# Projections cut into contraction steps between the attention steps of a one-core encoder layer

## The chip, the cores and the metric

The kernel runs on one core of a Trainium2 chip. The metric is the device time of one execution in microseconds (us). Five engines work beside each other: PE (TensorE, the matmuls), DVE (VectorE), ACT (ScalarE), POOL (GpSimd) and SP (SyncE, which issues nearly all DMAs here). They meet at semaphores only.

## The reference

One layer of a hybrid encoder, for 1024 prompt rows and 32 sample rows (1056 together):

```python
u = rmsnorm(h, g_attn)
qa, ka, va, logf, qb, kb, vb = project(u, w_in, b_forget)
oa = fox_prompt(qa, ka, va, logf)                 # 8 heads x 64, causal, decay in the logits
ob = swa_prompt(qb, kb, vb, rel_bias, sinks)      # 8 query heads, 2 kv heads, window 128
mixed = jnp.concatenate([rmsnorm(oa, g_out_a), rmsnorm(ob, g_out_b)], axis=-1)
h = h + mixed @ w_out
u = rmsnorm(h, g_ffn)
return h + (jax.nn.silu(u @ w_gate) * (u @ w_up)) @ w_down
```

Group A ("fox") is attention with a forget term over all earlier rows, and over 256 cached rows for the sample. Group B ("window") sees its own chunk of 64 rows and the two before. All products are float32.

## The kernel before, in words

Every float32 product is three matmuls of rounded parts: high by high, high by low, low by high (`product`, L444). A tensor's high part is made by an ACT copy with rounding, its low part by a subtraction on DVE or POOL.

The orders of all engines are written out by hand, in five stages.

- **Norm and forget gate** (up to 50 us): the rows are normed and turned into `u_hi`, `u_lo`.
- **Projections ahead of the attention** ("pre").
- **Window stage**: 18 units (two halves of the heads by nine row tiles), steps s = 0 to 19. A unit has one or two score blocks.
- **Fox stage**: 4 pairs of heads, each with 15 units of up to 512 queries by 128 keys, steps v = -9 to 61. The nine steps below 0 are a lead in which only the row minima of pair 0 and the projections of pair 1 run. Pair i has v = 15 i to 15 i + 14; j below is v modulo 15.
- **Output product, feed-forward and final norm** (from about 622 us): the change leaves them as they are, apart from where the first four tiles of the attention's output are read.

A projection of 128 columns of `w_in` (18 of them, `NW`) is done in three **chunks** of 384, 384 and 288 rows. One chunk is 8 contraction steps of 3 matmuls, so 24 matmuls; 54 chunks in all. In the kernel before a chunk is one **task** of `make_tasks` (L112), and so are the transposes: `otw` and `otx` (attention output back to rows), `amw` and `amx` (row minima to columns), `fk`, `fv`, `sk`, `sv`, `fc`, `ck` (keys, values, caches), `bias`, `negc`. Task n writes PSUM bank n % 2 (banks 0 and 1) and waits until ACT and DVE have emptied task n - 2 (L467).

PSUM banks: 0 and 1 tasks, 2 and 3 scores (one pair for all steps), 4 and 5 row minima, 6 and 7 values.

A window step s on PE: scores of block one, `window_minima(s+1)` (L533), tasks (`otw` of unit s-2 and perhaps a chunk), scores of block two, task `amw` of unit s+1, values of unit s-1. The minima go through DVE (L1364) and POOL (`window_offsets`, L1665: three small operations, the last at L1680) before PE can turn them (L506), and ACT copies them to `am_w` (L955). The scores take them in by a last matmul (L569). Then DVE adds the bias (L1376), ACT takes the exponential twice (L997, L998), POOL subtracts (L1662).

A fox step v on PE: `fox_scores(v)` (L618; lines 633, 639, 645), `fox_minima` (L592; lines 604, 613) of a later pair, tasks, `fox_values(v-1)` (L648), more tasks. ACT takes two exponentials for each of two heads (L1024, L1025), POOL makes the low part (L1710), and the values wait for it. `fox_scores(v)` waits until ACT has read the scores of v - 1 (`x_e`, L625).

The high parts of weights are made by ACT (L865), the low parts by POOL (L1647), for `w_in` and, in steps v = 42 to 49, for the eight blocks of `w_out` (`wo_lo`).

Chunks stand in 13 of the first 17 window steps, in the lead, in v = 2 to 4 and in nine steps each of pairs 1 and 2; the last pair (v = 45 to 59) has none.

## Time and profile before

| | us |
|---|---|
| median of three runs | 1565.09 |
| lowest, highest | 1561.29, 1565.28 |
| profiled execution | 1560.49 |
| its span | 1558.6 |
| PE busy in it | 1439.6 (92%) |
| DVE, ACT, POOL busy | 566.6, 475.5, 229.3 |
| mean granted TensorE clock | 0.952 of full speed |

A busy PE is not a PE at its peak: a matmul's recorded time contains its way through the array, so that two matmuls that start 0.17 us apart are both shown as 0.33 us long. What a stretch costs is read from the starts. The page's line of 40 slices shows the granted clock below full speed nearly everywhere in the first 16 slices (39 us each), and hardly ever behind them.

### The profile page before, as it was taken

How to read it: one execution, taken by the hardware profiler on the slowest of the kernel's cores; microseconds unless marked ns; L12 is line 12 of the kernel's file. 1: busy time of each engine (PE TensorE's matmuls, PEld its weight loads, DVE VectorE, ACT ScalarE, POOL GpSimd, SP SyncE). 2: the span in 40 equal slices, each digit the busy share in tenths (PEclk: the TensorE clock that was granted, in tenths of full speed). 3: DMA queues.
4: the chain of work that ended last, by engine and by line, in shares of the span. 5: the costliest groups of instructions: out<-in, count | busy, mean ns of one | idle time of the engine just before them, and what ended most of it. 6: DMA issues, size and time to landing. Idle time of an engine off the chain costs nothing.

```text
span 1558.6 us, 23321 instructions
## 1 busy us (share of the span) xinstructions
PE 1439.6 (92%) x9041; PEld 1322.6 (85%) x9041; DVE 566.6 (36%) x1366; ACT 475.5 (31%) x1044; POOL 229.3 (15%) x325
## 2 busy tenths in 40 slices
PE   5889889887999977999999999999999999999996
PEld 3778778775878755887999989998999899999996
DVE  6224453224132231454333251524243333334155
ACT  5224454245454475243321211111212111111103
POOL 2014444044343383000000000000000000000000
PEclk8999999888998977999999999999999999999998
DMA  7611111211112033111321202121111111120002
GB/s 186 106 31 51 31 39 46 77 52 53 62 45 74 15 109 126 49 40 58 95 55 41 68 16 67 34 62 42 41 41 41 42 41 41 41 68 14 28 1 111
DMA packets 104689, 87.41 MB, mean 56 GB/s; under 512 B 14336, under 2 KB 95328, under 8 KB 104072
## 3 DMA queue, kind: packets, MB, share of 16 engines
q1 hardware_dynamic: 104584, 85.91, 19.3%
q8 instruction: 79, 1.29, 0.3%
q14 instruction: 26, 0.21, 0.0%
HBM read 71.10 MB, written 14.89 MB: 55 GB/s over the span
## 4 chain that ended last, share of the span: by engine, by line
PE 84%; ACT 5%; DVE 3%; issue 3%; POOL 3%; DMA 2%; SPq 0%; DVEq 0%; ACTq 0%; POOLq 0%
PE ps L445 26%; PE ps L446 24%; PE ps L447 24%; PE ps L633 2%; PE ps L748 2%; ACT ph_x L1024 1%; ACT sp_x L1025 1%; DMA cb<-c_scratch 1%; POOL wo_lo L1647 1%; PE ps L645 1%; DMA out<-raw 1%; PE ps L564 1%; POOL pl_w L1662 1%; PE ps L604 1%; DMA out<-outb 0%
## 5 line engine op out<-in xcount | busy, mean ns | idle before, releaser
L1561 DVE TENSOR_TENSOR outs<-outs,ps 128x384 f32<-128x384 f32 (+1 forms) x264 | 134.5, 510 | 112.2 <-PE ps L447 111.6
L1546 DVE TENSOR_TENSOR gu<-ps,sg 128x384 f32<-128x384 f32 (+1 forms) x66 | 34.6, 524 | 253.7 <-PE ps L447 253.7
L1710 POOL TENSOR_TENSOR pl_x<-sp_x,ph_x 128x512 fp32r<-128x512 f32 (+5 forms) x120 | 100.8, 854 | 136.4 <-ACT sp_x L1025 135.2
L1183 ACT ACTIVATE h_hi<-gu 128x384 fp32r<-128x384 f32 (+1 forms) x66 | 32.9, 499 | 225.0 <-DVE gu L1546 225.0
L445 PE MATMUL ps<-f_hi,ff0hi 128*128 128x384 f32 (+1 forms) x264 | 87.2, 330 | 8.8 <-issue 5.8
L446 PE MATMUL ps<-f_lo,ff0hi 128*128 128x384 f32 (+1 forms) x264 | 86.8, 329 | 1.0 <-issue 1.0
L1177 ACT ACTIVATE sg<-ps 128x384 f32<-128x384 f32 (+1 forms) x66 | 30.5, 465 | 184.8 <-PE ps L447 184.8
L447 PE MATMUL ps<-f_hi,ff0lo 128*128 128x384 f32 (+1 forms) x264 | 86.3, 327 | 0.0
L445 PE MATMUL ps<-f_hi,ff1hi 128*128 128x384 f32 (+1 forms) x264 | 85.6, 324 | 0.0
L445 PE MATMUL ps<-f_hi,ff3hi 128*128 128x384 f32 (+1 forms) x264 | 85.6, 324 | 0.0
L445 PE MATMUL ps<-f_hi,ff2hi 128*128 128x384 f32 (+1 forms) x264 | 85.6, 324 | 0.0
L446 PE MATMUL ps<-f_lo,ff1hi 128*128 128x384 f32 (+1 forms) x264 | 85.2, 323 | 0.0
L446 PE MATMUL ps<-f_lo,ff2hi 128*128 128x384 f32 (+1 forms) x264 | 85.2, 323 | 0.0
L446 PE MATMUL ps<-f_lo,ff3hi 128*128 128x384 f32 (+1 forms) x264 | 85.2, 323 | 0.0
L447 PE MATMUL ps<-f_hi,ff1lo 128*128 128x384 f32 (+1 forms) x264 | 85.1, 322 | 0.0
L447 PE MATMUL ps<-f_hi,ff2lo 128*128 128x384 f32 (+1 forms) x264 | 85.1, 322 | 0.0
L447 PE MATMUL ps<-f_hi,ff3lo 128*128 128x384 f32 (+1 forms) x264 | 85.1, 322 | 0.0
L1024 ACT ACTIVATE ph_x<-ps,negc 128x512 fp32r<-128x512 f32 (+5 forms) x120 | 62.7, 523 | 72.9 <-PE ps L645 72.9
L445 PE MATMUL ps<-h_hi,ff4hi 128*128 128x384 f32 (+1 forms) x240 | 82.7, 345 | 0.9 <-DVE outs L1565 0.5
L445 PE MATMUL ps<-h_hi,ff5hi 128*128 128x384 f32 (+1 forms) x240 | 78.0, 325 | 0.0
L446 PE MATMUL ps<-h_lo,ff4hi 128*128 128x384 f32 (+1 forms) x240 | 77.5, 323 | 0.0
L447 PE MATMUL ps<-h_hi,ff4lo 128*128 128x384 f32 (+1 forms) x240 | 77.4, 323 | 0.0
(287 smaller groups left out, 3851.5 us busy)
## 6 DMA issues: line engine op xcount, KB each, us to landing
raw<-in_w_gate SPq DMA_DIRECT2D x22, 512.0 KB, 5.5
raw<-in_w_up SPq DMA_DIRECT2D x22, 512.0 KB, 5.1
raw<-in_w_down SPq DMA_DIRECT2D x22, 512.0 KB, 4.1
raw<-in_w_in SPq DMA_DIRECT2D x14, 512.0 KB, 4.1
cb<-c_scratch SPq DMA_DIRECT2D x4, 1312.0 KB, 7.2
xt<-in_x_prompt SPq DMA_DIRECT2D x8, 512.0 KB, 4.4
out<-outb SPq DMA_DIRECT2D x16, 256.0 KB, 2.6
raw<-in_w_out SPq DMA_DIRECT2D x8, 512.0 KB, 3.9
```

What stands on the lines that cost most here:

```text
L445: pe.matmul(out, wh, xh, start=start, stop=False)
L446: pe.matmul(out, wh, xl, start=False, stop=False)
L447: return pe.matmul(out, wl, xh, start=False, stop=stop)
L564: pe.matmul(ps[0:rows, 2 + kv, 0:2 * m].rearrange("p (x q) -> p x q", x=2), keys[hs, k0:k0 + rows], queries[half][hs, :, q], start=(part = ...
L633: pe.matmul(ps[0:rows, 2 + h, 0:n], keys[i % 2][hs, k0:k0 + rows], queries[i % 2][hs, q], start=(part == 0), stop=False)
L748: mm = pe.transpose(ps[:, banks[j], k * m:(k + 1) * m], src[0:m, (4 * j + k) * P:(4 * j + k + 1) * P], ident[0:m, 0:m])
L1024: act.activation(ph_x[2 * (v % 2) + h][0:rows, 0:n], ps[0:rows, 2 + h, 0:n], ACT.Exp, bias=decay, scale=-1.0)
L1177: act.activation(sg[c][:, 0:n], bank(c, n), ACT.Silu).then_inc(S["g_sg"], 1)
L1183: act.activation(h_hi[par][:, f, c0:c0 + n], gu[(f + c) % 2][:, 0:n], ACT.Copy).then_inc(S["g_hi"], 1)
L1546: dve.tensor_tensor(gu[(f + c) % 2][:, 0:n], bank(3 + c, n), sg[c][:, 0:n], ALU.mult)\
L1561: add = dve.tensor_tensor(y, y, bank(6 + o % 2, whole * P).rearrange("p (t m) -> p t m", t=whole), ALU.add)
L1710: pool.tensor_tensor(pl_x[at][0:rows, 0:n], sp_x[at][0:rows, 0:n], ph_x[at][0:rows, 0:n].bitcast(F32), ALU.subtract).then_inc(S["x_pl"], 1)
```

## The change

1. The chunks are no tasks any more. The 54 chunks are one row of 432 contraction steps; `FILL_W` gives each window step 5 or 6 of them, `FILL_X` each fox step 5 in the lead, 2 or 3 in pair 0, 4 to 6 in pairs 1 and 2, none in pair 3. They have banks 0 and 1 and semaphores (`pr_pe`, `pr_act`, `pr_dve`) to themselves.
2. Transposes and row minima now share banks 4 and 5: a transpose takes one, minima take both, and each waits (`bank_free`) until what was in its bank before has been emptied.
3. `window_minima` and `window_offsets` run two units ahead instead of one, and `amw` stands before the minima in its step.
4. In the last pair (from v = 46) the scores alternate between banks 2, 3 and 0, 1.
5. The low parts of `w_out` are made by DVE, in steps v = 46 to 53, no longer by POOL.
6. Rows 0 to 511 of the attention's output are loaded into `oq`, over the projections of pair 2, at step v = 51; before, tile 0 was loaded at v = 50 and tiles 1 to 3 behind the last values. `groups_norm(0)` runs in step v = 59.
7. The `fv` tasks of pair 0 stand at v = -6 instead of -9, and the order ahead of the window stage is regrouped.

```diff
+FILL_W = {s: n for s, n in enumerate((5, 5, 5, 5, 6, 6, 6, 5, 5, 5, 5, 5, 5, 5, 5, 6, 6, 6, 6, 6))}
+FILL_X = {v: 5 for v in range(-LEAD, 0)}
+FILL_X.update(enumerate((3, 2, 3, 2, 3, 3, 3, 3, 3, 2, 3, 2, 3, 2, 2)))
+for _i in range(1, PAIRS - 1):
+    FILL_X.update((NFU * _i + _j, _n) for _j, _n in enumerate((5, 5, 5, 6, 6, 5, 4, 4, 4, 4, 4, 5, 5, 5, 5)))
...
+    def task(place, kind, *args):
+        n = len(tasks)
+        tasks.append((kind, args))
+        b = 1 - held[-1][1][-1] if held else 0
+        held.append((("task", n), (b,)))
+        add(place, "task", n)
+
+    def minima(place, kind, *args):
+        held.append(((kind, *args), (0, 1)))
+        add(place, kind, *args)
...
     for s in range(NWU + 2):
         if s >= 2:
-            add(("w", s, 0), "otw", s - 2)
...
+            task(("w", s, 0), "otw", s - 2)
         if s + 1 < NWU:
-            add(("w", s, 1), "amw", s + 1)
+            task(("w", s, 0), "amw", s + 1)
+        if pending:
+            turned(("w", s), True)
+        project(("w", s, 1), FILL_W[s] // 2)
+        if s + 2 < NWU:
+            minima(("w", s, 1), "mw", s + 2)
+        project(("w", s, 2), FILL_W[s] - FILL_W[s] // 2)
...
+        n = FILL_X.get(v, 0)
+        project(("x", v, 1), n // 2 if v >= 0 else n)
+        if seg_at(v):
+            minima(("x", v, 1), "mx", *seg_at(v))
+        if v >= 0:
+            project(("x", v, 2), n - n // 2)
...
-OUT_SPLITS = NX - NFU - 3
+OUT_SPLITS = NX - NFU + 1
...
+        def score_bank(v):
+
+            return 0 if v > NX - NFU and v % 2 == 0 else 2
...
+            def fill(x, k0, k1):
+
+                w, c = divmod(x, 3)
+                if k0 == 0:
+                    pe.wait_ge(S["cw_lo"], w + 2)
+                    if x >= 2:
+                        pe.wait_ge(S["pr_act"], x - 1)
+                        pe.wait_ge(S["pr_dve"], lo_done(x - 2))
+                mm = project_steps(c, *cw[w % 2], x % 2, k0, k1)
+                if k1 == KB:
+                    mm.then_inc(S["pr_pe"], 1)
...
                 if s < NWU:
                     window_scores(WB0[s])
-                if s + 1 < NWU:
-                    window_minima(s + 1)
-                tasks("w", s, 0)
+                items("w", s, 0)
+                items("w", s, 1)
                 if s < NWU and WB0[s + 1] - WB0[s] == 2:
                     window_scores(WB0[s] + 1)
-                tasks("w", s, 1)
+                items("w", s, 2)
                 if 1 <= s <= NWU:
                     window_values(s - 1)
...
+                if 0 <= v - OUT_SPLITS < KB:
+                    k = v - OUT_SPLITS
+                    split_lo(SPLIT_OUT + k, raw2d[k % 3], wo_hi[:, k, :], wo_lo[:, k, :])
```

The first place is window step s = 5 on PE, which had no chunk before. `qw` and `ks` are scores, `am_w` their minima, the pair `ks_hi,qw_hi` in one row is the minima of a later unit, `ot_w` the output transposes, `tm_w` the transposes of minima. Before:

```order
577 L564 MATMUL ps<-qw_hi_147,ks_hi 128x256 x2
...
580 L569 MATMUL ps<-am_w_167,minus 128x256 x2
581 L549 MATMUL ps<-ks_hi,qw_hi_147 128x256 x4
582 L518 MATMUL ps<-ident,ot_w_170 128x128 x2
583 L518 MATMUL ps<-ident,ot_w_171 128x128 x2
584 L564 MATMUL ps<-qw_hi_147,ks_hi 128x256 x2
...
588 L506 MATMUL ps<-ident,tm_w_168 128x128 x2
```

And of the changed kernel, where three contraction steps (rows 567 to 575) stand ahead of the minima and three more behind row 580:

```order
560 L651 MATMUL ps<-qw_hi_147,ks_hi 128x256 x2
...
563 L656 MATMUL ps<-am_w_167,minus 128x256 x2
564 L609 MATMUL ps<-ident,ot_w_170 128x128 x2
565 L609 MATMUL ps<-ident,ot_w_171 128x128 x2
566 L597 MATMUL ps<-ident,tm_w_168 128x128 x2
567 L530 MATMUL ps<-u_hi,cw1hi 128x384
568 L531 MATMUL ps<-u_lo,cw1hi 128x384
569 L532 MATMUL ps<-u_hi,cw1lo 128x384
...
576 L636 MATMUL ps<-ks_hi,qw_hi_147 128x256 x4
577 L651 MATMUL ps<-qw_hi_147,ks_hi 128x256 x2
```

The transposes of the minima moved from behind the second scores to ahead of the first contraction steps, and the minima behind both; they now wait for the copy of those transposes out of bank 5.

The second place is fox step v = 7 on PE. Before:

```order
1499 L633 MATMUL ps<-q_hi_139,k_hi_141 128x512 x2
...
1502 L645 MATMUL ps<-am_x_152,minus 128x512 x2
1503 L604 MATMUL ps<-k_hi_145,q_hi_143 128x256 x2
1504 L613 MATMUL ps<-mask_l_51,mask_r_53 128x128 x2
1505 L613 MATMUL ps<-mask_l_52,mask_r_54 128x128 x2
1506 L445 MATMUL ps<-ph_x_99,vw_hi 128x512
```

Of the changed kernel:

```order
1439 L723 MATMUL ps<-q_hi_139,k_hi_141 128x512 x2
...
1442 L735 MATMUL ps<-am_x_152,minus 128x512 x2
1443 L530 MATMUL ps<-u_hi,cw1hi 128x384
1444 L531 MATMUL ps<-u_lo,cw1hi 128x384
1445 L532 MATMUL ps<-u_hi,cw1lo 128x384
1446 L689 MATMUL ps<-k_hi_145,q_hi_143 128x256 x2
1447 L698 MATMUL ps<-mask_l_51,mask_r_53 128x128 x2
1448 L698 MATMUL ps<-mask_l_52,mask_r_54 128x128 x2
1449 L530 MATMUL ps<-u_hi,cw1hi 128x384
```

One contraction step stands ahead of the minima and two behind them, where the step had none.

The third place is POOL around the first steps of the last pair (`pl_x` is the low part of the exponentials). Before:

```order
287 L1647 TENSOR_TENSOR wo_lo<-raw_62,wo_hi 128x1024
288 L1710 TENSOR_TENSOR pl_x_104<-sp_x_156,ph_x_101 128x512
289 L1710 TENSOR_TENSOR pl_x_105<-sp_x_157,ph_x_158 128x512
290 L1647 TENSOR_TENSOR wo_lo<-raw_60,wo_hi 128x1024
291 L1710 TENSOR_TENSOR pl_x_102<-sp_x_154,ph_x_99 128x384
```

Of the changed kernel:

```order
285 L1832 TENSOR_TENSOR pl_x_104<-sp_x_156,ph_x_101 128x512
286 L1832 TENSOR_TENSOR pl_x_105<-sp_x_157,ph_x_158 128x512
287 L1832 TENSOR_TENSOR pl_x_102<-sp_x_154,ph_x_99 128x384
288 L1832 TENSOR_TENSOR pl_x_103<-sp_x_155,ph_x_100 128x384
289 L1832 TENSOR_TENSOR pl_x_104<-sp_x_156,ph_x_101 128x256
```

The subtractions of `w_out` are gone from POOL; they stand on DVE between its minima.

## Rows read from the trace of the kernel before

**Rows 1.** View of windows: busy us of each engine in each stage

```profile
core 0: us, PE busy (x) PEld busy (x) DVE busy (x) ACT busy (x) POOL busy (x), PEclk, DMA share, GB/s
49.70:116.70 67.00, 55.02 (x337) 52.42 (x335) 16.59 (x41) 19.10 (x36) 11.17 (x9) 0.90 0.36 72
116.70:254.50 137.80, 124.81 (x932) 111.92 (x931) 66.41 (x273) 68.56 (x215) 60.54 (x118) 0.93 0.16 43
254.50:314.30 59.80, 47.56 (x313) 42.29 (x314) 16.40 (x59) 15.79 (x43) 11.48 (x14) 0.91 0.20 62
314.30:376.10 61.80, 55.22 (x397) 42.50 (x393) 17.85 (x63) 31.69 (x71) 28.50 (x37) 0.89 0.17 51
376.10:461.90 85.80, 78.68 (x569) 67.01 (x568) 23.30 (x78) 41.59 (x95) 33.51 (x40) 0.96 0.19 57
461.90:550.30 88.40, 80.65 (x570) 68.75 (x570) 24.08 (x79) 42.82 (x96) 31.70 (x38) 0.94 0.14 42
550.30:606.40 56.10, 45.82 (x279) 32.15 (x278) 9.99 (x32) 35.42 (x76) 40.82 (x41) 0.80 0.25 76
606.40:622.00 15.60, 7.26 (x39) 6.10 (x40) 5.62 (x14) 6.72 (x19) 0.48 (x2) 0.50 0.79 279
622.00:1558.60 936.60, 913.54 (x5460) 878.41 (x5458) 360.18 (x684) 187.77 (x341) 0.00 (x0) 0.99 0.16 48
```

**Rows 2.** Timeline ahead of the window stage: start, us, engine, instruction [idle <-releaser]

```profile
64.64 0.48 PE L479 MATMUL ps<-ident,win_k 128*128 128x128 f32 x1 [4.76 <-ACT outb L933]
116.36 0.42 PE L506 MATMUL ps<-ident,tm_w 128*128 128x128 f32 x2 [3.49 <-POOL tm_w L1680]
```

**Rows 3.** Timeline of window step 5, all engines

```profile
155.44 0.39 PE L564 MATMUL ps<-qw_hi,ks_hi 64*128 64x256 f32 x2
155.94 0.36 ACT L955 ACTIVATE am_w<-ps 128x256 fp32r<-128x256 f32 x1
...
158.29 0.40 ACT L998 ACTIVATE sp_w<-sp_w 128x256 f32<-128x256 f32 x1
...
160.28 0.41 PE L506 MATMUL ps<-ident,tm_w 128*128 128x128 f32 x2 [1.81 <-POOL tm_w L1680]
```

**Rows 4.** Timeline of PE in two fox steps without and one with a chunk

```profile
347.26 0.50 PE L633 MATMUL ps<-q_hi,k_hi 64*128 64x512 f32 x2
...
351.03 0.50 PE L633 MATMUL ps<-q_hi,k_hi 64*128 64x512 f32 x2 [0.81 <-ACT sp_x L1025]
...
393.81 0.38 PE L633 MATMUL ps<-q_hi,k_hi 64*128 64x256 f32 x2
...
395.30 0.33 PE L446 MATMUL ps<-u_lo,cw0hi 128*128 128x384 f32 x1
395.47 0.33 PE L447 MATMUL ps<-u_hi,cw0lo 128*128 128x384 f32 x1
...
400.43 0.33 PE L633 MATMUL ps<-q_hi,k_hi 64*128 64x128 f32 x2
```

**Rows 5.** Timeline of PE where pair 1 begins

```profile
382.00 0.27 PE L459 MATMUL ps<-ident,kvt 128*32 128x128 f32 x1 [2.39 <-ACT vw_hi L979]
```

**Rows 6.** Timeline of the last pair: scores of steps 49 and 50, and POOL

```profile
571.06 0.50 PE L633 MATMUL ps<-q_hi,k_hi 64*128 64x512 f32 x2
...
575.07 0.50 PE L633 MATMUL ps<-q_hi,k_hi 64*128 64x512 f32 x2 [0.88 <-ACT sp_x L1025]
...
575.92 2.49 POOL L1710 TENSOR_TENSOR pl_x<-sp_x,ph_x 128x512 fp32r<-128x512 f32 x2
```

**Rows 7.** Groups by line: the same subtraction on POOL and on DVE

```profile
L1647 POOL TENSOR_TENSOR wo_lo<-raw,wo_hi 128x1024 fp32r<-128x1024 f32 x8 | 19.0, 2370 | 6.5 <-ACT wo_hi L865 6.5
L1240 DVE TENSOR_TENSOR ff0lo<-raw,ff0hi 128x1024 fp32r<-128x1024 f32 x12 | 14.7, 1224 | 5.1 <-ACT ff0hi L865 4.9
```

**Rows 8.** Timeline of DVE where the decays of pair 0 land

```profile
277.55 0.30 DVE L1398 CUSTOM_DVE_ANT_0 ps<-ps,cb 128x128 f32<-128x128 f32 x1 [8.36 <-DMA cb<-c_scratch]
```

**Rows 9.** Timeline of PE at the first transpose of the output product

```profile
614.78 1.94 PE L748 MATMUL ps<-ident,raw 128*128 128x128 f32 x8 [4.15 <-DVE raw L1495]
```

More of the change, by code:

```diff
@@ L1901, in _ @@
             for s in range(NWU + 2):
-                after_tasks("w", s, 0)
+                for part in range(3):
+                    after_tasks("w", s, part)
                 if s == NWU:
```

557 lines of the change are left out of this document (302 added, 255 removed).

## The prediction

> **What bounds the kernel now.** I read the page first: PE is busy 92% of the span and has 84% of the chain that ended last, so the time falls only if PE waits less, or streams faster. The view of windows says where it does not stream. From 622 us on PE is busy 913.5 of 936.6 us at a clock of 0.99 [rows 1]; the change leaves that stage alone. The eight stages between 49.7 and 622 us last 572.3 us; in them PE has idled for 77 us (the sum of us less PE busy over rows 1 without the last), and its clock is 0.80 to 0.96 in the attention, where it should be 1.00. A granted clock of 0.93 is full speed with stretches at 1.2 instead of 2.4 GHz; in every stage they follow on steps in which PE had gaps.
>
> Idle time is not the whole loss, since the record of a matmul hides about 0.15 us behind each wait. So I count each stage from starts: two matmuls of a chunk start 0.17 us apart (395.30, 395.47 [rows 4]), and in the timeline the other forms start 0.13 (288 columns), 0.23 (512), 0.12 (256, or a pair on half arrays) and 0.11 us (transposes) apart. Multiplied by their counts, the eight stages need 47.7, 100.8, 39.3, 41.2, 67.0, 67.2, 27.6 and 2.7 us, 393.5 us of the 572.3. The other 179 us are what can be won. In a fox step with a chunk little is lost: step 17 lasts 6.6 us (393.81 to 400.43), of which the chunk is 24 x 0.173 = 4.15 and the rest of its instructions 2.0; 0.45 us are over. Step 6 without a chunk lasts 3.77 us for 2.46 us of matmuls, and ends in a wait for ACT's exponentials [rows 4]. That is the case for spreading: a step lasts the longer of its chain (scores, exponentials, copy) and PE's own work.
>
> **The change part by part.** One contraction step is 3 matmuls, 0.52 us for 384 columns and 0.40 for 288, 0.48 on average. Their number is the same, 432; only waits and clock can change. I take for a step of the new kernel the longer of the chain seen in steps without a chunk and matmuls plus 0.45 us.
>
> Ahead of the window stage (67.0 us): the wait of 4.76 us behind ACT's copies goes, since 64 contraction steps now stand around the key transposes [rows 2]; the matmuls behind it, which started 0.32 us apart at the half clock, give some 1.6 back. The wait of 3.49 us at the end stays in another form: the offsets of unit 1 stand on POOL behind a weight's low part (2.4 us each, as in [rows 7]), and `amw` of unit 1 needs them. New are the minima of units 0 and 1 right behind the chunks that they need, 0.7 us. Gain 7, between 3 and 11.
>
> Window stage: 17 steps in 137.8 us, 8.1 us each [rows 1]. The wait of 1.81 us for the offsets goes, since they are made two units ahead [rows 3]. In its place stands another. The minima share banks with `amw`, whose copy by ACT is queued behind the four exponentials of the first block. These end 3.25 us after the first score (155.44 to 158.69), 2.95 without the wait that goes; with the copy (0.36) the bank is free at 3.3 to 3.4 [rows 3]. PE gets there after scores 0.5, transposes 0.7 and two or three contraction steps, at 2.3 to 2.8. It stands for 0.6 to 1.1 us in each step. Behind that wait: minima 0.35, scores 0.55, three contraction steps 1.5, values 1.4, so 7.2, and 0.2 for the changes of kind: 7.4. DVE's chain, 3.4 + 0.5 + 1.7 of minima + 0.8 of the next bias add = 6.4, fits in it. 14 full steps at 7.4, and units 0, 8 and 9 at 5.5, 6.3 and 6.7, make 122. Gain 16, of which 7 is work moved into pair 0 (90 contraction steps instead of 104 stand here). Bounds: 0, if each step still takes 8.1; 26, if no bank wait appears.
>
> Behind the window and the lead (59.8 us): 63 contraction steps instead of 64. The decays land 8 us after the last window values [rows 8]; PE now has about 9 us of work there, so most of that wait goes. But `fv`, `amx` and `fk` stand right behind minima of the step before and need the same banks: PE waits for DVE's reduction, about 1.4 us each time, four times, and `fv` is still three transposes on two banks (some 2.3 us). Gain 4, between -3 and 10.
>
> Pair 0 (61.8 us): 39 contraction steps instead of 24. Step by step the longer of chain and work gives 57.0; `fk` and `fc` of pair 1 stand ahead of minima in step 0, and ACT empties them behind four exponentials, 1.5 more. 58.5. Gain 3, between -5 and 7.
>
> Pairs 1 and 2 (85.8 and 88.4 us): 72 contraction steps each as before. All steps but the first two become work plus 0.45. Where a pair begins, `fv` fills both banks, the third transpose waits (2.39 us [rows 5]), its copy waits for a store, and the exponentials stand behind it; 8.4 us were lost there in two steps of pair 1 and 9.8 in pair 2. Five contraction steps now stand ahead of it, which leaves about 4.9. In step j = 6 `fk` and `fc` must be emptied before the minima: 2.0 new. Work 66.9 + 13 x 0.45 + 4.9 + 2.0 and 1 for the other transposes is 80.9. Gain 5 and 7, between -3 and 18 together.
>
> Pair 3 (56.1 us): no contraction steps, PE's matmuls are 27.6. Its steps of 512 columns took 4.0 us (571.06 to 575.07 [rows 6]) and more, with POOL's 2.37 us of `wo_lo` ahead of `pl_x`. The eight of them cost 19.0 us on POOL, and 9.8 on DVE [rows 7], where nobody waits: DVE was busy 10 of 56 us [rows 1]. With two pairs of score banks the exponentials no longer wait for the next scores, but the values still wait for POOL (2.5 us in a step [rows 6]): I work out 3.35 us per step of 512. The start gets the full clock, since step 44 is full. Sum 46.5, gain 9.6; between 3 and 17.
>
> The rows give the two subtractions apart, 1.22 us on DVE and 2.37 on POOL [rows 7]; none has them side by side. If DVE's eight hold POOL up, that is at most 8 x 1.22 = 9.8 us, and the pair gains nothing (a rival, below). The Trainium skill (SBUF — State Buffer, Who interferes with whom) speaks for it: a DVE instruction with two SBUF inputs and a GpSimd one that reads SBUF shut each other out for the whole instruction.
>
> Transition (15.6 us): `groups_norm(0)` stands two steps earlier, so the 4.15 us [rows 9] shrink, but the last `otx` now stands behind it on ACT and DVE, and PE waits for all of these. Gain 2, between 0 and 5.
>
> Sum: 7 + 16 + 4 + 3 + 5 + 7 + 9.6 + 2 = 53.6 us. The profiled execution took 1560.5, so 1506.9. The median of the runs is 4.6 above it; I take 1508, between 1506.9 and 1511.5.
>
> **The rivals.**
>
> Waits form again in new places. Transposes and minima that share banks each wait behind ACT's exponentials, POOL's 2.5 us for 512 columns [rows 6] limit the steps of pair 0, and only what rows 2, 3 and 6 show directly is won: 5 + 17 x 0.5 + 10 = 24 us. 1537. For it: POOL is busy 40.8 of 56.1 us and ACT 35.4 in the last pair [rows 1]. Against it: in pairs 1 and 2 both are below half.
>
> The waits go nearly whole. With no gap left PE keeps 2.4 GHz through the attention, and the bank waits fall short of PE's own work. Then 0.45 us stay in each of 62 steps (28), 5 at the start of each pair (20), 20 ahead of the window stage, in the lead and in the transition, and 26 in the chain of the last pair: 94 of 179. Gain 85: 1475. For it: filled steps keep 0.45 us already now [rows 4]. Against it: rows 3 put a late copy ahead of every minima.
>
> Slower. The place is `bank_free` ahead of the minima: PE is in order, so behind a late copy of ACT everything stands, contraction steps too. If the copy comes 1 us later than I count in each window and fox step, since ACT has a chunk's copy and a weight's high part in its queue as well, then 62 steps lose 62 us, and the gain of 54 is gone: 1573. It decides from 0.9 us per step on.
>
> Cutting the contraction costs more than it gives. The 0.45 us that step 17 keeps belong to some four changes of kind on PE, 0.11 each [rows 4]; some 90 more of them cost 10 us, if the banks change as dearly: 1518. The Trainium skill (TensorE: Matmul & The Clock Gate, Why this matters for your kernels) advises to run a loop contiguously through the contraction; by that rule the chunks should have stayed whole. The trace disagrees: the steps without a chunk are where PE waits [rows 4].
>
> DVE holds POOL. In v = 46 to 53 each of the eight subtractions delays `pl_x` by its 1.22 us, the last pair gains nothing, and 44 us are left: 1518.
>
> **How the numbers follow.** Forecast 0.40 (its own range 1490 to 1525), waits form again 0.20, waits go nearly whole 0.18, dear cuts 0.05, DVE holds POOL 0.07, slower 0.06, and 0.04 for no difference, if POOL and ACT set every step. This kernel's measurement can tell about 0.3% (4.7 us) from no change. Faster 0.90, same 0.04, slower 0.06. The range goes from the whole gain to the rival with 24 us: 1475 to 1541.
>
> **What would show it.** Right: window steps of 7.4 us with a wait before the minima named after ACT's `am_w`; clock at 1.00 from 116 to 550 us; pairs 1 and 2 at 81 us; no wait on `tm_w` in steps; `wo_lo` of 1.2 us on DVE. Wrong: window steps of 8 us, a clock still at 0.93, or `pl_x` on POOL longer than 1.25 us while DVE splits. The forecast fails if pairs 1 and 2 do not shrink although their clock rises.

## The result, and the profile after

| | before | after |
|---|---|---|
| median of four runs, us | 1563.19 | 1547.63 |
| lowest, highest | 1560.83, 1565.28 | 1543.27, 1549.80 |
| profiled execution, span | 1560.49, 1558.6 | 1547.3, 1545.5 |

The ratio is 0.9904, 95% interval 0.9876 to 0.9933: faster by 1%, 15.6 us, where 54 were forecast. 1547.6 lies outside the range of 1475 to 1541. With six more runs on another chip the ratio was 0.9877 (0.9847 to 0.9906).

The view of windows of the changed kernel, cut at the places that correspond to those of [rows 1], except the first, 43.00, which lies 29 matmuls further ahead (the columns are the same):

```profile
core 0: us, PE busy (x) PEld busy (x) DVE busy (x) ACT busy (x) POOL busy (x), PEclk, DMA share, GB/s
43.00:105.40 62.40, 57.69 (x370) 54.58 (x370) 16.41 (x41) 18.36 (x37) 9.37 (x9) 0.95 0.42 81
105.40:234.70 129.30, 113.54 (x885) 100.39 (x882) 66.27 (x271) 65.96 (x215) 62.00 (x119) 0.96 0.14 40
234.70:286.80 52.10, 44.31 (x307) 39.58 (x308) 16.20 (x59) 15.22 (x38) 10.57 (x13) 1.00 0.28 81
286.80:358.40 71.60, 66.96 (x445) 50.78 (x443) 20.37 (x68) 33.48 (x76) 28.98 (x37) 0.91 0.14 41
358.40:447.30 88.90, 83.09 (x570) 67.01 (x569) 23.59 (x75) 41.23 (x96) 33.66 (x39) 0.98 0.18 55
447.30:535.50 88.20, 82.42 (x568) 66.60 (x567) 23.59 (x75) 40.67 (x94) 31.27 (x38) 0.98 0.15 48
535.50:589.10 53.60, 42.82 (x279) 29.99 (x278) 20.62 (x39) 38.09 (x79) 27.06 (x32) 0.84 0.32 105
589.10:603.90 14.80, 6.45 (x42) 5.39 (x42) 5.97 (x16) 6.97 (x20) 0.48 (x2) 0.58 0.51 172
603.90:1545.50 941.60, 916.33 (x5458) 881.21 (x5456) 360.13 (x684) 187.37 (x341) 0.00 (x0) 0.98 0.16 48
```

The clock rose in pairs 1 and 2, from 0.96 and 0.94 to 0.98, though not to the 1.00 that was forecast, and the two pairs together did not shrink: the test that the prediction named for its own failure. And the last row, whose work was left alone, grew by 5 us.

Several kernels below have the same code in some stages, so a stage can be averaged over traces. The table is in us, the first row from PE's first matmul on; before is the mean of three traces (its profile, `b1_before_again`, `p6_before_pad36`), after of four (its profile, `e0_after_again`, `p1_pad24`, `p2_pad8`); the feed-forward part of two each. The forecasts are those of the prediction, with the lead's 4 us in the second row.

| stage | before | after | gain | forecast |
|---|---|---|---|---|
| first matmul to first window scores | 109.7 | 98.0 | 11.7 | 7 |
| window stage and lead | 197.1 | 181.6 | 15.5 | 20 |
| pair 0 | 63.9 | 68.9 | -5.0 | 3 |
| pair 1 | 87.5 | 90.4 | -2.9 | 5 |
| pair 2 | 88.5 | 89.1 | -0.6 | 7 |
| pair 3 | 56.0 | 53.6 | 2.4 | 9.6 |
| transition | 16.0 | 14.8 | 1.2 | 2 |
| feed-forward part | 792.2 | 798.2 | -6.0 | 0 |

The output product and the tail give 0.4; the sum is 16.7. Of the 37 us that are missing, pairs 0 to 2 hold 23.5, pair 3 7.2, the feed-forward part 6, window and lead 4.5; the first stage gave 4.7 too much. Part of the last two only crossed the border between these stages. The prediction kept a wait for the offsets of unit 1 ahead of the window stage; it now stands in its first step:

```profile
108.27 0.66 PE L597 MATMUL ps<-ident,tm_w 128*128 128x128 f32 x2 [2.17 <-POOL tm_w L1799]
```

Where the pairs lose it, step 24 shows (pair 1, no wait in it). PE's timeline of the changed kernel (start, us, instruction):

```profile
418.39 0.44 PE L723 MATMUL ps<-q_hi,k_hi 64*128 64x384 f32 x2
...
419.12 0.42 PE L735 MATMUL ps<-am_x,minus 64*128 64x384 f32 x2
419.47 0.40 PE L530 MATMUL ps<-u_hi,cw1hi 128*128 128x288 f32 x1
419.71 0.29 PE L531 MATMUL ps<-u_lo,cw1hi 128*128 128x288 f32 x1
419.84 0.29 PE L532 MATMUL ps<-u_hi,cw1lo 128*128 128x288 f32 x1
...
420.24 0.29 PE L532 MATMUL ps<-u_hi,cw1lo 128*128 128x288 f32 x1
420.46 0.50 PE L689 MATMUL ps<-k_hi,q_hi 64*128 64x512 f32 x2
420.81 0.28 PE L698 MATMUL ps<-mask_l,mask_r 64*128 64x128 bf16 x4
421.02 0.40 PE L530 MATMUL ps<-u_hi,cw1hi 128*128 128x288 f32 x1
...
421.78 0.30 PE L532 MATMUL ps<-u_hi,cw1lo 128*128 128x288 f32 x1
421.92 0.39 PE L530 MATMUL ps<-ph_x,vw_hi 128*128 128x512 f32 x1
...
423.37 0.38 PE L723 MATMUL ps<-q_hi,k_hi 64*128 64x256 f32 x2
```

Two contraction matmuls start 0.13 us apart (419.71, 419.84). Scores and minima use 64 rows of the array, contraction steps 128. At a turn from one to the other, and in the interval behind it, the starts are 0.1 us further apart: 0.22 at 420.24, 0.35 at 419.12 and 420.46, 0.24 at 419.47. Without the turns the same places take 0.13, 0.25, 0.24 and 0.13 us (below, `e7_hybrid`). A change of PSUM bank alone does not do it: from the fill to the values, both on 128 rows, the interval is 0.14 us (421.78, 421.92). No idle time is recorded for any of it. The step lasts 4.98 us (418.39 to 423.37), about 0.85 over its streaming time (its matmuls at the intervals of the prediction), not the 0.45 that the forecast took.

The waits of PE over pairs 0 to 2 of the changed kernel (us in total, times, longest):

```profile
PE ps L689 <- DVE k_lo L1422: 6.0, 3, 2.0
PE ps L616 <- ACT vw_hi L1081: 3.2, 2, 1.6
PE ps L544 <- ACT vw_hi L1081: 3.0, 2, 1.5
```

All three are waits for banks 4 and 5: minima (L689) behind the cached keys (`fc`), output transposes (L616) and the third value transpose (L544) behind the values' copy. Behind such waits the clock can fall, and what that costs two executions show. Step 1 of pair 0, with the same instructions and no wait in it, in the changed kernel's profile and in that of `p1_pad24`:

```profile
294.64:301.93 7.29, 7.29 (x29) 5.03 (x28) 1.41 (x4) 2.00 (x4) 1.97 (x2) 0.54 0.00 0
```

```profile
292.24:296.57 4.33, 4.33 (x27) 2.96 (x26) 1.47 (x6) 1.99 (x4) 2.00 (x2) 1.00 0.00 0
```

At a clock of 0.54 it takes 7.3 us, at 1.00 4.3. Over pairs 0 to 2 the four traces have 14 to 31 us at half clock and last 248.4 us on average; the fastest of the four at each step adds up to 241.2.

In the window stage ACT is late. Step 5 of the changed kernel, which answers to [rows 3]:

```profile
142.79 0.28 PE L656 MATMUL ps<-am_w,minus 64*128 64x256 f32 x2
144.58 0.63 PE L609 MATMUL ps<-ident,ot_w 128*128 128x128 f32 x4 [1.50 <-ACT ot_w L1119]
...
142.83 0.39 ACT L1006 ACTIVATE qw_hi<-ps 128x288 fp32r<-128x288 f32 x1
143.12 1.04 ACT L965 ACTIVATE cw0hi<-raw 128x1024 fp32r<-128x1024 f32 x1
144.06 0.64 ACT L1119 ACTIVATE ot_w<-ps 128x256 f32<-128x256 f32 x2
```

A chunk's copy and a weight's high part stand ahead of `ot_w`'s copy. The wait for the offsets of [rows 3] is gone from the steps behind the first; this one has its place.

### The profile page after: what moved, and what is told of

Same layout as the page of the kernel before. It is cut to its first block, busy times and chain, and to the rows that moved or that the text cites. A ratio compares the mean times of both kernels' runs of the same rounds, so it can differ in the third digit from the quotient of the medians.

```text
span 1545.5 us, 23325 instructions
## 1 busy us (share of the span) xinstructions
PE 1439.7 (93%) x9041; PEld 1312.5 (85%) x9041; DVE 579.1 (37%) x1374; ACT 472.9 (31%) x1044; POOL 214.5 (14%) x317
## 4 chain that ended last, share of the span: by engine, by line
PE 86%; ACT 5%; DVE 4%; issue 3%; DMA 1%; POOL 1%; SPq 0%; DVEq 0%; ACTq 0%
PE ps L530 27%; PE ps L531 25%; PE ps L532 25%; PE ps L723 2%; PE ps L848 2%; PE ps L689 1%; ACT sp_x L1132 1%; PE ps L735 1%; DMA out<-outb 1%; DVE ps L1476 1%; PE ps L636 1%; DMA out<-raw 1%; ACT ph_w L1103 1%; PE ps L651 1%; DVE raw L1723 0%
## 5 line engine op out<-in xcount | busy, mean ns | idle before, releaser
L530 PE MATMUL ps<-u_hi,cw1hi 128*128 128x384 f32 (+1 forms) x216 | 78.4, 363 | 0.0
L530 PE MATMUL ps<-u_hi,cw0hi 128*128 128x384 f32 (+1 forms) x216 | 78.2, 362 | 0.0
```

What stands on the lines that cost most here:

```text
L530: pe.matmul(out, wh, xh, start=start, stop=False)
```

## The experiments

All ratios are against the kernel before, measured beside each version. A time a little above or below that of another version is no difference where the intervals of their ratios overlap; there the stages in the profiles decide.

**The changed kernel again** (`e0_after_again`).

> The changed kernel once more, for its spread and for the feed-forward part, whose code the change does not touch: from its first matmul to the first transpose of the output it took 798.7 us in the changed kernel's profile and 792.6 in the one before, with three waits of about 3 us in both, but 20.4 us at half clock after against 6.8 us before. Theory 'chance': the half clock behind such a wait comes and goes between executions; the part takes 791 to 800 us here, and the time is 1541 to 1550. Theory 'caused': the earlier start of the part or what stands ahead of it brings the half clock; the part takes 798 to 800 again.

1544.56 us, ratio 0.9877 (0.9847 to 0.9906). Feed-forward part 797.6 us, 17 us of it at half clock. It leans to "caused"; the kernel before, again, decides it:

> The kernel before once more, for its feed-forward part, whose code the change leaves alone: 792.8 us from its first matmul to the first transpose of the output in the one profile of it, with 6.8 us at half clock, against 795.1 to 800.9 us, with 13 to 20 us at half clock, in the profiles of the changed kernel and of three variants of it. Theory 'chance': 795 to 800 here too, so none of the miss is the change's. Theory 'caused': 791 to 794 again.

One run: 1564.88 us, the part 791.5 us, 6.8 us at half clock. Caused, but not by as much as two traces say: in the nine traces of the programs below that have as many wait instructions as the changed kernel the part took 793.5 to 798.9 us, 796.3 on average, 4 us more than the two of the kernel before.

**Minima ahead of the whole fill** (`e1_minima_first`).

```diff
-        project(("x", v, 1), n // 2 if v >= 0 else n)
+        project(("x", v, 1), 0 if v >= 0 else n)
```

> The minima of a segment stand right behind the scores, and the whole fill of the step behind them, instead of half a fill on either side. Theory 'turns': TensorE pays for each turn between 64-row and 128-row matmuls (in the changed kernel's trace 0.22 us from the offsets of the scores to a projection and 0.09 from a projection to the minima, against 0.125 straight from the offsets to the minima, and 0.18 against 0.09 from the minima's keys to the masks); 28 steps of pairs 0 to 2 lose one piece each, 28 x 0.28 = 8 us, so the time is 1540 (1537 to 1543) and those pairs' steps without a wait have 0.55 us over the streaming time where they had 0.85. Rival 'cover': the first half of the fill covered the time in which VectorE and ScalarE leave the banks that the minima take; gaps appear ahead of the minima, 10 steps or more by 0.5 us and over, and the time is 1547 to 1555.

1554.05 us, ratio 0.9949 (0.9928 to 0.9970): 9.5 us slower than the changed kernel beside it (1544.56). Both theories hold, each in its own steps. The plain steps fell to 0.45 us over streaming (step 24: 4.98 to 4.62 us). The steps with transposes at their head lost more; the waits over pairs 0 to 2:

```profile
PE ps L689 <- DVE k_lo L1422: 8.7, 3, 3.1
PE ps L689 <- DVE og_x L1458: 4.7, 5, 1.1
PE ps L689 <- issue: 3.7, 3, 1.2
```

The waits of the minima went from 7.8 us to 17.1, and the half clock in these pairs from 20 us to 48. So the first half of a fill does cover the banks, and in a plain step the cut costs up to 0.4 us.

**Fill placed by step** (`e7_hybrid`). Both findings in one rule:

```diff
-        project(("x", v, 1), n // 2 if v >= 0 else n)
+        ahead = n if v < 0 or at.get(("x", v, 0)) or j == 1 else 0
+        project(("x", v, 1), ahead)
...
-            project(("x", v, 2), n - n // 2)
+            project(("x", v, 2), n - ahead)
```

> In steps of a pair with no transposes at their head the minima stand right behind the scores and the whole fill behind them (as in e1_minima_first); in the others, and in the second step of a pair, the whole fill stands between the transposes and the minima. e1_minima_first showed both sides: its steps without transposes went from 0.85 to 0.45 us over the streaming time (step 24: 4.98 to 4.62 us), its steps with transposes at the head lost 1 to 3 us each (step 21: 7.70 to 10.30). Theory 'turns and shared banks' (a turn between 64 and 128 rows costs 0.1 to 0.2 us, and the minima wait for whoever had banks 4 and 5 just before): the 28 plain steps keep 0.35 to 0.40 us each, 10 us; the steps with transposes, which now have a whole fill over the evictions, lose their waits (2.0 us three times behind the cached keys, 0.5 at steps 11 and 13), 5 us or more: time 1531 (1527 to 1536). Rival 'later is late': the minima come later in those steps, VectorE's reductions with them, and the offsets of the next group wait on POOL; gain under 5 us.

1526.73 us, ratio 0.9775 (0.9753 to 0.9797), just under what the first theory said (1527 to 1536). Pairs 0, 1, 2 took 60.8, 84.2 and 84.7 us. The same place of step 24, uncut:

```profile
407.54 0.42 PE L736 MATMUL ps<-am_x,minus 64*128 64x384 f32 x2
407.79 0.40 PE L690 MATMUL ps<-k_hi,q_hi 64*128 64x512 f32 x2
408.03 0.29 PE L699 MATMUL ps<-mask_l,mask_r 64*128 64x128 bf16 x4
408.25 0.40 PE L531 MATMUL ps<-u_hi,cw1hi 128*128 128x288 f32 x1
```

0.25 and 0.24 us where 0.35 and 0.35 stood, and one turn where there were three. Of the 28 plain steps 27 are shorter than in the changed kernel at full clock, by 0.20 to 0.42 us, 9.5 us together. And the wait behind the cached keys is half:

```profile
PE ps L690 <- DVE k_lo L1423: 2.9, 3, 1.0
```

**Chunks in bursts** (`e2_bursts`).

```diff
-FILL_X.update(enumerate((3, 2, 3, 2, 3, 3, 3, 3, 3, 2, 3, 2, 3, 2, 2)))
+FILL_X.update(enumerate((0, 0, 7, 8, 8, 0, 0, 0, 0, 0, 8, 8, 0, 0, 0)))
...
+    FILL_X.update((NFU * _i + _j, _n) for _j, _n in enumerate((0, 8, 8, 8, 8, 8, 8, 0, 0, 8, 8, 8, 0, 0, 0)))
```

> The change's banks and queues, but the fills of the pairs not spread: whole chunks of 8 contraction steps at the steps that had them in the kernel before (5 of 15 in pair 0, 9 in pairs 1 and 2), none in the others. Theory 'turns and shared banks': the spreading gave no more than its turns cost; steps without a fill go back to waits (0.5 to 1 us each, over 0.5 us for the exponentials), steps with one lose nothing, so pairs 0 to 2 together stay within 5 us of the changed kernel's 249 us, and the time within 1541 to 1552. Rival, the prediction's own 'spread work takes the waits away' (5 and 7 us gained in pairs 1 and 2 by it): pairs 1 and 2 take back those gains, 10 to 15 us more, 1556 to 1562.

1554.03 us, ratio 0.9948 (0.9930 to 0.9967), between the theories. Pairs 0 to 2 took 253.2 us against 249 (the first theory's bound of 5), the rest was the feed-forward part (800.4). The bursts' fills are cut too (4 steps on either side of the minima), so a filled step keeps 0.8 to 0.9 us over streaming, and one without a fill up to 1.25. Spreading with the cuts was worth 4 to 5 us, and not by its waits alone, since the bursts have 45 us at half clock in these pairs where the changed kernel has 20; spread and uncut (`e7_hybrid`, 14 us at half clock) the three pairs take 229.7 us, 23 less than in bursts. Bursts without a cut were not run, so how much of the 23 us is spreading and how much the missing cuts is open.

**Output transposes late in the window steps** (`e3_otw_late`).

```diff
-            task(("w", s, 0), "otw", s - 2)
...
+            task(("w", s, 2), "otw", s - 2)
```

> The transposes of a window unit's output stand at the end of a step's fills, not at the head of the step. In the changed kernel TensorE waits there 7.7 us in 8 steps for ScalarE's copy of the output, which stands behind the exponentials. Theory 'place': the waits go and with them some half clock; the window part is 6 to 10 us shorter than the changed kernel's 129.3 to 181.4, time 1539 (1536 to 1543). Rival 'queue': ScalarE's queue sets the step, so the wait moves to the offsets or the minima (those of the minima grow from 3.3 us to 8 or more), and the time stays within 3 us of the changed kernel's.

1541.47 us, ratio 0.9864 (0.9843 to 0.9885), which is not told apart from the changed kernel's 0.9877. The profile decides for the rival "queue": window and lead took 183.7 us, not less than 181.4. The waits for `ot_w` are gone, those of the minima (L636) are there instead:

```profile
PE ps L636 <- issue: 10.1, 11, 1.7
PE ps L636 <- ACT am_w L1057: 3.3, 2, 2.5
PE ps L636 <- ACT outb L1068: 2.6, 3, 1.3
```

**The start of a pair, first try** (`e4_pair_start`).

```diff
+            if j == 1 and v < NX:
+                task(("x", v, 0), "fv", i, 8, 1)
-            for a in ((0, 4), (4, 4), (8, 1)):
+            for a in ((0, 4), (4, 4)):
```

(and `otx` of the third chunk at j = 2, `fc` behind the values)

> At a pair's start the third transpose group of the values goes to the head of the next step, the last output transposes of the pair before go one step later, and the transpose of the cached keys goes to the end of its step, behind the values. In the changed kernel's trace TensorE waits at these places 1.5 to 1.8 us (third group), 1.6 us (output transposes behind the eviction of the values) and 2.0 us (minima behind the cached keys), three times each: about 15 us. Theory 'banks 4 and 5 in order': what waits there waits for one bank or the other, so with other work between the waits go: 8 to 13 us less, time 1537 (1534 to 1541). Rival 'ScalarE': the evictions and stores that it does at a pair's start are as many as before and the exponentials are behind them; the waits come back ahead of the values or the scores, and the gain is under 4 us.

1546.59 us, ratio 0.9906 (0.9885 to 0.9927): no gain in the time. In pair 1 steps 15 and 16 took 19.0 us, and 18.1 and 18.7 in the two profiles of the changed kernel, all with half clock in them; in pair 2 the same steps fell from 17.5 to 15.5. The minima now stood behind the third transpose's values (4.8 us in two waits). The attention was 4 to 5 us shorter, and the feed-forward part took 800.9 us. The gain is as small as the rival said, for another reason, as the second try shows. The second try (`e8_pair_start_late`, on top of `e7_hybrid`) leaves a whole step between (also `otx` of the third chunk at j = 2, and half of the fill ahead of the minima at j = 1):

```diff
+        if j == 1 and NFU < v < NX:
+            task(("x", v, 3), "fv", i, 8, 1)
```

> e7_hybrid, and where a pair begins the third transpose group of the values stands behind the values of the second step (not behind those of the first), and the last output transposes of the pair before one step later. Two steps lose 7.4 us there in pair 1 and 7.9 in pair 2 in e7_hybrid's trace. Theory 'banks 4 and 5': each of the three waits (1.5 for the third group, 1.6 for the output transposes behind the values' copy, 1.0 and over at the minima) now has other work between, so 2 to 4 us go per pair: time 1519 (1515 to 1523). Rival 'ScalarE's queue', as e4_pair_start had it: copies, stores and four exponentials are a chain of about 8 us however TensorE is ordered; the two steps together stay within 1 us and the time is 1525 to 1528.

1525.05 us, ratio 0.9751 (0.9725 to 0.9778). Pairs 1 and 2 took 81.0 us each at a clock of 1.00, and steps 15 to 17 19.5 us where they had 22.8: "banks 4 and 5" is right in the pairs. But the feed-forward part took 804.0 us and gave 10 us of it back.

**Two parts of the last pair.** `wo_lo` on POOL in the same steps (`e5_wo_pool`):

```diff
+                if 0 <= v - OUT_SPLITS < KB:
+                    k = v - OUT_SPLITS
+                    split_lo(SPLIT_OUT + k, raw2d[k % 3], wo_hi[:, k, :], wo_lo[:, k, :])
```

(in POOL's loop, and taken out of DVE's)

> The low parts of the output projection's weights are made on POOL (2.4 us each in the kernel before) in the same eight steps of the last pair instead of on VectorE (1.2 us each); all else as changed. Theory 'banks': the last pair (53.6 us to its last step) is set by the evictions at its start, by banks 4 and 5 and by the minima, so it moves by 0 to 3 us: 1546 to 1549. Theory 'POOL' (the prediction's: 9.6 us gained in that pair, most of it by freeing POOL): the waits of the values on POOL, 3.7 us in six steps, grow by 8 x 1.2 us, and the pair takes 60 to 63 us: 1552 to 1556.

1547.31 us, ratio 0.9893 (0.9870 to 0.9917). The pair took 56.9 us instead of 53.6, its waits for `pl_x` 7.9 us instead of 3.7. So moving `wo_lo` was worth 3.3 us in the pair, just over what "banks" allowed and far from 9.6; in the whole time it does not show (1544.56 and 1547.63 us for the changed kernel).

And one pair of score banks (`e6_score_bank`):

```diff
-            return 0 if v > NX - NFU and v % 2 == 0 else 2
+            return 2
```

> The changed kernel with one pair of score banks in the last pair, as the kernel before had it. Theory 'it gave something there': TensorE waits again 0.6 to 0.9 us for the exponentials in each of the eight or nine steps of 384 or 512 columns, 3 to 6 us: the last pair takes 57 to 60 us instead of 53.6, time 1549 to 1552. Rival 'POOL sets those steps' (pl_x, 2.5 us for 512 columns, and 1.2 for 256): the wait only moves from the values to the scores, the pair stays within 1.5 us, time 1544 to 1548.

1548.56 us, ratio 0.9924 (0.9894 to 0.9954). The pair took 55.0 us: waits for the exponentials 5.3 us instead of none, those for POOL 1.1 instead of 3.7. The rival is right: the second score banks are worth 1.4 us.

**The window stage**, on top of `e7_hybrid`. The whole fill ahead of the minima (`e10_window_ahead`):

```diff
-        project(("w", s, 1), FILL_W[s] // 2)
+        project(("w", s, 1), FILL_W[s])
```

> e7_hybrid, and in the window steps the whole fill stands between the transposes and the minima, none behind the second scores. No more and no fewer turns between 64 and 128 rows. Theory 'cover': the waits of the minima for ScalarE's copy (3.3 us in six steps) and for VectorE's output division go, those of the output transposes (8 us in nine steps) stay: 3 us less, 1523. Rival 'exponentials': the second scores come 1.5 us later, their exponentials too, and the output transposes' wait of the next step grows by as much: 1530 or more.

1541.04 us, ratio 0.9857 (0.9831 to 0.9882): 14 slower than its base, window and lead 197.2 us. The rival "exponentials" in its effect, dearer than it said, and at another place: the waits for `ot_w` grew by only 2.5 us, to 10.5, while the scores came to wait 9.1 us, in eleven steps, for VectorE to read the scores before.

The half fill ahead of the transposes (`e11_fill_first`):

```diff
+        project(("w", s, 0), FILL_W[s] // 2)
         if s >= 2:
             task(("w", s, 0), "otw", s - 2)
```

> e7_hybrid, and in the window steps the first half of the fill stands ahead of the transposes, not behind them. Theory 'cover': the output transposes wait 8.0 us in nine steps for ScalarE's copy, at most 1.6 each; 1.2 to 1.5 us of contraction steps ahead of them take that away; the minima behind wait for the copy of the offsets, which ScalarE does behind the exponentials anyway, 3 to 5 us more than now: 3 to 5 us less in all, 1522. Rival 'ScalarE': ScalarE's queue is what the step lasts, the time stays at 1526 to 1528.

1532.42 us, ratio 0.9806 (0.9781 to 0.9832), 6 slower by the medians, with intervals that overlap a little; window and lead 187.9 us instead of 181.5 decide it. Both theories missed: the minima came to wait for VectorE's output division, 10.8 us in eight waits. Of three other orders none beats the one that was there.

**The feed-forward part.** Its matmuls, copies and transfers are the same in all kernels. Its loop on PE has four passes of 864 matmuls, so it jumps back three times. The timeline of PE behind the second jump, of the kernel before, the changed one, and the second try on the start of a pair:

```profile
1080.62 0.44 PE L445 MATMUL ps<-f_hi,ff0hi 128*128 128x384 f32 x1 [2.86 <-issue]
1084.47 0.45 PE L446 MATMUL ps<-f_lo,ff0hi 128*128 128x384 f32 x1 [0.78 <-issue]
```

```profile
1061.57 0.44 PE L530 MATMUL ps<-f_hi,ff0hi 128*128 128x384 f32 x1 [3.20 <-DVE ff4lo L1352]
1065.87 0.69 PE L531 MATMUL ps<-f_lo,ff0hi 128*128 128x384 f32 x1 [1.52 <-issue]
```

```profile
1039.29 0.44 PE L533 MATMUL ps<-f_hi,ff0hi 128*128 128x384 f32 x1 [2.93 <-DVE ff4lo L1355]
1043.45 0.48 PE L533 MATMUL ps<-f_hi,ff0hi 128*128 128x384 f32 x1 [2.83 <-issue]
```

Two stops in each, the second with nothing to wait for. The first follows all three jumps in every trace of the programs without added wait instructions; the second, which the expectation below puts in each pass, follows one of them in the kernel before, one or two in the changed one, all three in `e8_pair_start_late`. It stands behind 16, 10 and 6 matmuls of the pass; the three programs have 386, 398 and 405 wait instructions on TensorE. So wait instructions were added ahead of the loop, long met:

```diff
-            pe.wait_ge(S["c_lo3"], 2 * TILES)
+            for _ in range(1 + 2 * 24):
+                pe.wait_ge(S["c_lo3"], 2 * TILES)
```

(two waits make one instruction)

> The changed kernel with 24 more wait instructions on TensorE, all long met, just ahead of the loop of the feed-forward part. In every trace so far a second stop follows the one at the head of each loop pass, with nothing late but the code: behind 16 matmuls in the kernel before (386 wait instructions on TensorE), behind 10 in the changed one (398), behind 9 in the bursts (400), behind 6 in the two kernels with 405; at two instructions a matmul that is one fixed place in the program's length. Theory 'code': 24 more instructions put that place ahead of the loop, the second stops go, and the part takes 790 to 795 us instead of 795 to 801; time 1541 (1537 to 1544). Rival 'data': the second stop is a wait for weights or copies; nothing changes, 1545 to 1548.

1524.85 us, ratio 0.9779 (0.9752 to 0.9806): 20 us faster for 24 instructions that do nothing. Not only the second stops are gone but the first ones as well, which the expectation had not said; one of 0.5 us is left where the first pass begins. The recorded stops were 11.1 us in the changed kernel's profile, and 20.5 us at half clock followed them; here no half clock is left in the part. The part by windows:

```profile
717.90:1497.80 779.90, 778.45 (x4772) 768.59 (x4770) 288.91 (x553) 130.89 (x208) 0.00 (x0) 1.00 0.15 43
```

And the page's row of the instruction queue (packets, MB), of the changed kernel and of this one:

```profile
q8 instruction: 79, 1.29, 0.3%
```

```profile
q8 instruction: 52, 0.85, 0.2%
```

27 packets of 16 KB less, 9 for each of the three jumps back: the loop's code is not fetched again. The packets of the versions below bear this out, 9 more for each stop that is left.

With 8 instructions instead of 24 (`range(1 + 2 * 8)`):

> The changed kernel with 8 more wait instructions at the same place. Theory 'code': the second stop stands behind 6 matmuls, as in e8_pair_start_late, where it lasted 2.1 to 3.0 us in each pass; it gets longer than behind 10 (0.4 to 1.7 us), the part takes 799 to 804 us, time 1549 (1546 to 1552). Rival 'data': behind 10 as in the changed kernel, 1545 to 1548.

1552.39 us, ratio 0.9935 (0.9912 to 0.9958). The second stop stands behind 6 matmuls and lasts 1.7 to 2.8 us, the part takes 803.2 us. "Code", in both directions; "data" falls.

And the kernel before with 36 (`range(1 + 2 * 36)`):

> The kernel before with 36 more wait instructions on TensorE ahead of the loop of the feed-forward part (422 in all, as in p1_pad24). Theory 'loop stays': its feed-forward part takes 780 us instead of 792, as in p1_pad24; time 1550 (1546 to 1553), and the change against it, at one and the same place of the loop, is worth p1_pad24's 1525 to this. Rival: it is the changed kernel's order that gained there; the part takes 790 or more, 1560 to 1564.

1549.67 us, ratio 0.9910 (0.9889 to 0.9931); the part takes 780.6 us with 52 packets, and the stop at the start of the first pass is 1.7 us. Ahead of it no code changed. With the loop at the same place, then, the change is worth 1549.7 against 1524.9 us (0.9779 / 0.9910 = 0.987 by the ratios): 20 to 25 us of attention, of which the place of the loop took back 4 to 6 in the changed kernel, and 12 in `e8_pair_start_late` (804.0 against 792.2).

**The versions that beat both.** The second try on the start of a pair with 20 instructions ahead of the loop; then also the transposes of step j = 5 behind the values; then 16 instructions instead of 20:

```diff
         if j == 5 and 0 <= v < NX:
-            task(("x", v, 0), "amx", i, 2)
+            for h in range(2):
+                task(("x", v, 3), "otx", i, 0, h)
+            task(("x", v, 3), "amx", i, 2)
```

> e8_pair_start_late with 20 more wait instructions at the same place. There pairs 1 and 2 took 81.0 us each, 3.2 and 3.7 less than in e7_hybrid, and yet the time was 1525.1 against 1526.7: its feed-forward part took 804.0 us against 794.2. Theory 'code': the part takes 790 to 795 us, and the time is 1515 (1511 to 1519). Rival: the part takes 800 or more again and the time stays at 1525.

1509.27 us, ratio 0.9665 (0.9639 to 0.9691). The part took 784.3 us, one stop left (61 packets).

> p3_best_pad, and the output transposes of a pair's first chunk and the transpose of its third offsets stand at the end of step j = 5, not at its head. In the last pair, which has no fills, TensorE waits there for ScalarE's copy (up to 1.9 us) and then for VectorE to empty the bank (2.0 us), and the step takes 8.8 us for 3.2 us of matmuls. Theory 'place': the scores of the step and their exponentials go ahead of the waits, 3 us gained in the last pair and 0 to 1 in the others: 1512 (1508 to 1515). Rival 'chain': the waits move behind the values, and the next scores stand behind them; within 1 us of p3_best_pad.

1504.63 us, ratio 0.9629 (0.9597 to 0.9661). The last pair fell from 53.7 to 51.1 us, pairs 1 and 2 to 80.4: "place" by the profile, while the two ratios alone are not told apart. Two stops left (70 packets).

> p4_best_late with 16 instead of 20 extra wait instructions on TensorE ahead of the loop (421 in all, against 425; p1_pad24 had 422). p1_pad24 had no stop at the head of any pass and 52 packets of code on the instruction queue instead of 79; p3_best_pad kept the stop in one pass (61 packets), p4_best_late in two (70). Theory 'loop stays': how far the loop lies behind the block's edge decides whether its code is fetched again; at the place of p1_pad24 no pass fetches, 52 packets, the feed-forward part takes 780 us and not 787: 1498 (1495 to 1502). Rival 'by chance of time': each pass fetches or not by chance at any place, 61 packets or more, 1503 to 1508.

**1499.32 us, ratio 0.9595 (0.9573 to 0.9617)**, no stop left, 52 packets, the part 778.7 us. Its runs lie within 2.7 us (1497.96 to 1500.65), those with 20 instructions within 10 and 16. What decides whether the code is fetched again stays open: no jump fetched with 421 and 422 wait instructions (three programs), one and two of three did with 425 (two programs), and that is too little for a rule.

## Why the prediction was wrong

- **The step that failed**: "All steps but the first two become work plus 0.45". The 0.45 us were read in steps whose chunk stood in one piece [rows 4]; the change cuts the fill around the minima, and a cut costs 0.20 to 0.42 more. In 27 plain steps of pairs 0 to 2 that is 9.5 of the 23.5 us missing there. The prediction had it as a rival, "Cutting the contraction costs more than it gives", priced at 10 us and given a chance of 0.05. The mechanism was the right one and its cost belonged in the sum; that the price comes out so near is in part luck, since it was worked out for some 90 changes of kind over the whole attention, and 9.5 us are 27 cuts. The Trainium skill (TensorE: Matmul & The Clock Gate, Why this matters for your kernels) advises, for matmuls of under 512 rows, to loop contiguously through the contraction, all of it before the next DMA. No run here tests that advice: between the pieces PE had other matmuls and no DMA to wait for, and no run had the chunks whole in banks of their own, since `e2_bursts` (1554 us) cuts them around the minima too. What is shown is that fills of 2 to 6 steps do better uncut (1527 us against 1545 to 1548).
- **The full clock was taken for granted.** The steps were added up at 2.4 GHz. In four traces pairs 0 to 2 of the changed kernel have 14 to 31 us at half clock, behind the waits for banks 4 and 5, which makes at least 7 us (248.4 on average against 241.2). Where those waits are gone (`e8_pair_start_late`) the clock is 1.00 in all three pairs. Such differences stand between executions of one program too, so a step of one profile is compared with a step of another only at equal clock.
- **The rest of the pairs**: the start was put at 4.9 us over streaming and measured about 7.8 and 7.2 (steps 15 and 16, 30 and 31, a part of each at half clock), 8.5 in pair 3, since three transposes on two banks, the copies of ACT behind a store, and the output transposes wait for each other. With fills uncut and the order mended the 81.0 us of the forecast were reached in both pairs, and 60.8 in pair 0, where 58.5 were forecast. (The terms that the prediction lists for a pair add up to 80.7, not 80.9, which changes nothing.)
- **Pair 3** (9.6 forecast, 2.4 measured): `wo_lo` gave 3.3 and the score banks 1.4; steps 51 to 53, of 512 columns, took 3.5 us on average, near the forecast (3.35). The loss is at the start, where the forecast full clock did not come (step 46 ran at 0.50 and took 7.5 us), and in step 50, 8.9 us for 3.2 of matmuls at a clock of 0.65, where transposes wait for banks with no fill to cover them. "DVE holds POOL" was wrong in its price: `pl_x` of 512 columns took 1.30 us on average in the last pair with `wo_lo` on DVE and 1.26 with it on POOL (`e5_wo_pool`). The prediction's sign for it, "longer than 1.25 us", could not decide, since the kernel before is over it too (1.27). But its mechanism is there, and only the order kept it cheap: the one that started second waited for the one that ran. POOL did so once for the whole of a `wo_lo`:

```profile
553.32 1.23 DVE L1352 TENSOR_TENSOR wo_lo<-raw,wo_hi 128x1024 fp32r<-128x1024 f32 x1 [0.76 <-ACT wo_hi L965]
553.38 1.24 POOL L1845 TENSOR_TENSOR tm_x<-small,tm_x 128x8 f32<-128x8 f32 x1
```

This small operation takes 0.19 to 0.22 us everywhere else in the trace, and 0.21 at this place with `wo_lo` on POOL. Otherwise DVE was mostly second: four of its eight subtractions started with 0.36 to 0.67 us of a `pl_x` still to run and took 1.43 to 1.75 us, the others 1.22 as in [rows 7].
- **Window and lead** (20 forecast, 15.5 measured): the 17 steps were put at 122 us and took 129.3, with the wait ahead of the minima for `am_w` where it was expected (3.3 us in six waits). Not foreseen was `ot_w` behind a chunk's copy and a weight's high part (7.7 us in eight), and the 2.2 us for the offsets of unit 1 stood here and not ahead of the stage. The lead was better than forecast (52.1 us instead of 55.8).
- **Ahead of the window** (7 forecast, 11.7 measured): right in kind; the 4.76 us of [rows 2] went and most of the half clock with it, and in place of the 3.49 us stands one wait of 2.2 us, in the window stage. No run takes the parts of the change that act here and in the window stage one by one (two units ahead, the regrouped order), so which of them gave what is read from the traces and not tested.
- **"The change leaves that stage alone"**, said of the feed-forward part, is true of its work and wrong of its time: 12 more wait instructions moved its loop in the code, and that cost 4 to 6 us.
- **The rival "slower"** had the right place, the minima behind late copies in banks 4 and 5, and too high a price: up to 0.8 us in seven window steps and up to 2.0 us in seven steps of pairs 0 to 2, not 1 us in each of 62.

## What to carry to other kernels

When a filler is spread over steps, count the turns that each piece adds, from starts in the trace and not from idle time, and put the whole piece where it covers a wait, or where it adds no turn. Compare steps of two profiles only at the same granted clock. Where two kinds of work share banks, leave a step of other work between one and the next. And when a stage whose code was not touched changes its time, look at the row of the instruction queue: a loop can gain or lose 1% by where it stands in the program.

## What the hardware showed that was not expected

- A turn of TensorE between 64 and 128 rows of the array costs about 0.1 us in each of the intervals around it (0.35 against 0.25 us, 0.22 against 0.13), without a gap in the record. A change of bank at 128 rows costs nothing that shows (0.14 us).
- A loop of 864 matmuls a pass on TensorE stopped for 2.6 to 3.3 us at its head, after each of its three jumps back, and after one to three of them for up to 3.3 us more a few matmuls later; 24 instructions ahead of it took both away, and the clock stayed at 1.00: 798.9 to 779.9 us. The place of the second stop moved by one matmul for two instructions (16, 10, 9 and 6 matmuls for 386, 398, 400 and 405 or 406 wait instructions).
- Where a `wo_lo` on DVE and a POOL operation overlapped, the one that started second lost about what the first still had to run, less 0.14 us: POOL's 0.21 us became 1.24 behind 1.17 us of DVE's `wo_lo`, DVE's 1.22 us became 1.75 behind 0.67 us of POOL's `pl_x`.
